# Five buffers for the sample group's state halves, another order on the sync queue and VectorE, and earlier staging of weights

**Profile.** The page is one execution under the profiler, slowest core; times in us unless marked ns, Lnnn a source line. Parts: engine busy times, 40 slices in busy tenths (PEclk is TensorE's granted clock), DMA queues, the critical chain, the costliest instruction groups (busy, mean ns, idle before and its releaser), DMA issues.

```text
span 1042.2 us, 19879 instructions; the slowest of 8 cores (1018.2 to 1042.2 us)
## 1 busy us (share of the span) xinstructions
PE 893.6 (86%) x6883; PEld 540.6 (52%) x6959; DVE 445.8 (43%) x676; ACT 433.3 (42%) x776; POOL 290.0 (28%) x305
## 2 busy tenths in 40 slices
PE   0569999999999972899999999998749987569996
PEld 0437676676776731554465456444424444334673
DVE  3466887877868742111241133113311235321321
ACT  2227877868878631331152134114512233211321
POOL 0014554655645530130031013002422015410120
PEclk9769999999999986899999999998978999979999
DMA  7963465467673498773567448834677745774792
GB/s 251 339 227 55 69 102 83 62 103 99 90 115 46 63 203 210 240 266 134 173 207 304 162 163 263 334 131 167 177 240 204 259 166 171 233 225 159 222 355 90
DMA packets 60484, 186.62 MB, mean 179 GB/s; under 512 B 4386, under 2 KB 38306, under 8 KB 45220
## 3 DMA queue, kind: packets, MB, share of 16 engines
q1 hardware_dynamic: 59540, 166.47, 47.9%
q0 software_dynamic: 848, 18.88, 15.4%
HBM read 186.38 MB, written 36.70 MB: 214 GB/s over the span
## 4 chain that ended last, share of the span: by engine, by line
PE 59%; DMA 16%; issue 7%; ACT 7%; DVE 5%; SPq 2%; POOL 1%; DVEq 0%; ACTq 0%; POOLq 0%
PE ps L883 22%; PE ps L863 18%; PE ps L604 9%; DMA wf<-w_in 5%; PE ps L780 5%; DMA nffn<-nffn 3%; DMA srs<-S0f 3%; DMA shs<-S0f 3%; DMA y<-Xb 1%; PE ps L608 1%; ACT hT L1210 1%; POOL Sr L510 1%; DVE rt L1002 1%; SPq L403 1%; DVE rt L1003 1%
## 5 line engine op out<-in xcount | busy, mean ns | idle before, releaser
L863 PE MATMUL ps<-h2T,wring 128*128 128x384 bf16 (+1 forms) x1536 | 257.0, 330 | 5.3 <-DVE S0f L1090 3.7
L883 PE MATMUL ps<-wring,aT 128*128 128x512 bf16 x1061 | 237.5, 379 | 1.8 <-issue 0.3
L579 POOL TENSOR_TENSOR aT<-rl 128x384 bf16<-128x384 f32 (+1 forms) x96 | 84.1, 876 | 456.8 <-ACT rl L1378 448.1
L863 PEld LDWEIGHTS ps<-h2T,wring 128*128 128x128 bf16 x1536 | 153.9, 101 | 95.5 <-issue 18.1
L883 PEld LDWEIGHTS ps<-wring,aT 128*128 128x128 bf16 x1088 | 105.9, 98 | 126.6 <-issue 1.1
L1378 ACT ACTIVATE rl<-ps 128x384 f32<-128x384 f32 (+1 forms) x192 | 89.6, 471 | 189.9 <-PE ps L863 189.4
L604 PE MATMUL ps<-hT,win 128*128 128x128 bf16 x2176 | 138.2, 224 | 27.1 <-ACT hT L1210 14.1
L604 PEld LDWEIGHTS ps<-hT,win 128*128 128x128 bf16 x2176 | 129.8, 101 | 35.1 <-issue 35.1
L608 PE MATMUL ps<-win,hT 128*128 128x512 bf16 x526 | 130.6, 393 | 14.8 <-DVE win L934 11.5
L1125 DVE TENSOR_TENSOR aT<-rl 128x384 bf16<-128x384 f32 (+1 forms) x96 | 59.4, 626 | 184.5 <-ACT rl L1378 184.5
L608 PEld LDWEIGHTS ps<-win,hT 128*128 128x128 bf16 x544 | 50.8, 100 | 71.9 <-issue 19.0
(11 more groups left out here) (125 smaller groups left out, 1038.2 us busy)
## 6 DMA issues: line engine op xcount, KB each, us to landing
wring<-wu_s SPq DMA_DIRECT2D x48, 1024.0 KB, 5.1
wring<-wd_s SPq DMA_DIRECT2D x48, 1024.0 KB, 7.8
wf<-w_in SPq DMA_DIRECT2D x16, 1024.0 KB, 11.1
xt<-x SPq DMA_DIRECT2D x17, 512.0 KB, 4.0
Xb<-x SPq DMA_DIRECT2D x17, 512.0 KB, 5.9
y<-Xb SPq DMA_DIRECT2D x17, 512.0 KB, 8.3
wu_s<-w_up POOLq DMA_DIRECT2D x8, 1024.0 KB, 12.8
wd_s<-w_down POOLq DMA_DIRECT2D x8, 1024.0 KB, 14.0
```

What stands on the lines that cost most here:

```text
L579: g.tensor_tensor(out=aT[:, f, 0:n], in0=rl[m % 4][:, 0:n], in1=rl[m % 4][:, 0:n], op=ALU.mult).then_inc(g_aT, 1)
L863: mm = pe.matmul(ps[bank][:, 0:n], lhsT=wup[w % NR][:, kc, (f % 4) * 128:(f % 4 + 1) * 128], rhs=h2T[:, kc, 0:n], start=kc == 0, stop=kc == 7)
L883: mm = pe.matmul(ps[2 * l + half], lhsT=aT[:, 4 * q + f, l * 128:(l + 1) * 128], rhs=wdn[w % NR][:, f, half * 512:(half + 1) * 512], start ...
```

**Starting point.**

| what | value |
|---|---|
| time, median of 3 runs (lowest to highest) | 1042.02 us (1041.81 to 1045.35) |
| profiled execution: its own time, span of the slowest core | 1043.81 us, 1042.2 us |
| spans of the 8 cores | 1018.2 to 1042.2 us |
| busy share PE / DVE / ACT / POOL | 86% / 43% / 42% / 28% |
| chain that ended last: PE, DMA, issue | 59%, 16%, 7% |
| DMA queues: sync queue, GpSimd's queue | 47.9%, 15.4% of 16 engines' span |
| state loads and stores, 512 KB, issue to landing, min / median / max | 3.9 / 7.8 / 10.9 us |

**Task.**

```python
def chunk_gla(q, k, v, log_g, s0):      # per chunk of 64 tokens, S is (dk, dv) per head
    ...
    def step(S, inp):
        ...
        o = jnp.einsum('bhts,bhsv->bhtv', A, vb) + jnp.einsum('bhtd,bhdv->bhtv', qb * jnp.exp(b), S)
        k_dec = kb * jnp.exp(b_last - b)
        S_new = S * jnp.exp(b_last[:, :, 0, :])[..., None] + jnp.einsum('bhsd,bhsv->bhdv', k_dec, vb)
        return S_new, o
    ...

def mixer(h, pos, s_ret, s_hg, w_in, ret_norm_w, hgrn_norm_w, lb, w_out):
    proj = h @ w_in                     # 1024 -> 4096: q, k, v, gate of both head groups
    ...
    o_r, s_ret_new = chunk_gla(rq, rk, rv, log_g_ret, s_ret)     # 4 retention heads, 128 x 128 states
    ...
    o_h, s_hg_new = chunk_gla(hq, k_in, v_in, log_f, s_hg)       # 4 HGRN2 heads, 128 x 128 states
    ...
    return o @ w_out, s_ret_new, s_hg_new

# prompt (zero states) and sample group (given states, 8 tokens each), the same weights:
    xp = xp + mp
    hp = rmsnorm(xp, norm_ffn_w[l])
    xp = xp + jnp.square(jax.nn.relu(hp @ w_up[l])) @ w_down[l]  # 1024 -> 4096 -> 1024
    y_prompt = rmsnorm(xp, final_norm_w)
# outputs: y of both groups, and the final states of both head groups for prompt and samples
```

**Patch.** The places `S0f` become five; the fifth lies where the prompt's final states `Sr` and `Sh` were, so its first load waits for their store. The load of unit `u + 4` is put ahead of the store of unit `u` on the sync queue, and waits for the store of `u - 1`, which was issued one piece earlier; before, it stood behind the store of `u` and waited for that. On VectorE the add of a state update is put ahead of the square that it followed. The rows of `y` are stored at piece 7 of a block and the rows of `x` loaded at piece 10; before, both were at piece 9. Staging issues two transfers per tile from tile 1 on, in place of one.

```diff
--- before.py
+++ after.py
@@ -123,6 +123,7 @@
         epst = A("epst", [1], F32)
         nmixT = A("nmixT", [8], F32)
         rowm = A("rowm", [16], F32)
+        at_S = A.at
         Sr = A("Sr", [4, 128], F32)
         Sh = A("Sh", [4, 128], F32)
         qkT = A("qkT", [8, 128], BF16)
@@ -174,11 +175,13 @@
         assert A1.at <= at_ogT + 8 * NT * 128 * 2
 
 
+
         A2 = Places(nc, at_ogT)
         S0f = [A2(f"S0f{k}", [8, 128], F32) for k in range(4)]
         S0b = [A2(f"S0b{k}", [8, 128], BF16) for k in range(2)]
         Vexp = [A2(f"Vexp{k}", [8, 128], BF16) for k in range(2)]
         assert A2.at <= at_ogT + 8 * 12 * 128 * 2
+        S0f.append(Places(nc, at_S)("S0f4", [8, 128], F32))
 
 
         A3 = Places(nc, at_win)
@@ -282,8 +285,8 @@
 
         a_c = sem("a_c")
 
-        d_s0 = [sem(f"d_s0_{k}") for k in range(4)]
-        d_s1 = [sem(f"d_s1_{k}") for k in range(4)]
+        d_s0 = [sem(f"d_s0_{k}") for k in range(5)]
+        d_s1 = [sem(f"d_s1_{k}") for k in range(5)]
         a_s0b = sem("a_s0b")
         g_vx = sem("g_vx")
         p_os = sem("p_os")
@@ -379,12 +382,15 @@
 
                 h, half = u // 2 % 4, u % 2
                 src = (sret, shg)[u // 8]
-                if u >= 4:
-                    sp.wait_ge(d_s1[u % 4], 16 * (u // 4))
+                if u >= 5:
+                    sp.wait_ge(d_s1[u % 5], 16 * (u // 5))
+                elif u == 4:
+
+                    sp.wait_ge(d_st, 32)
                 elif u == 0:
 
                     sp.wait_ge(p_pm, 9)
-                sp.dma_start(out=S0f[u % 4], in_=src[8 * half:8 * half + 8, h, :, :].rearrange("j p v -> p j v")).then_inc(d_s0[u % 4], 16)
+                sp.dma_start(out=S0f[u % 5], in_=src[8 * half:8 * half + 8, h, :, :].rearrange("j p v -> p j v")).then_inc(d_s0[u % 5], 16)
 
             def store_state(u):
                 h, half = u // 2 % 4, u % 2
@@ -393,7 +399,7 @@
                     sp.wait_ge(a_s1, u + 1)
                 else:
                     sp.wait_ge(v_s1, u - 7)
-                sp.dma_start(out=dst[8 * half:8 * half + 8, h, :, :].rearrange("j p v -> p j v"), in_=S0f[u % 4]).then_inc(d_s1[u % 4], 16)
+                sp.dma_start(out=dst[8 * half:8 * half + 8, h, :, :].rearrange("j p v -> p j v"), in_=S0f[u % 5]).then_inc(d_s1[u % 5], 16)
 
             def load_x(b):
                 for l, i in enumerate(BLOCKS[b]):
@@ -446,25 +452,26 @@
                     sp.dma_start(out=shp.rearrange("h p v -> p h v"), in_=Sh).then_inc(d_st, 16)
                 b, k = divmod(n, 16)
                 if n == 16 * SAMPLE[0] - 8:
-                    for u in range(4):
+                    for u in range(5):
                         load_state(u)
                 for half in range(2):
 
 
                     u = n - 16 * SAMPLE[half] - 7
                     if 0 <= u < 8:
+                        if u >= 1 and 8 * half + u + 4 < 16:
+                            load_state(8 * half + u + 4)
                         store_state(8 * half + u)
-                        if half == 0 or u < 4:
-                            load_state(8 * half + u + 4)
-                if k == 9:
-                    if b >= 1:
-                        store_y(b - 1)
-                    if b + 1 < NB:
-                        load_x(b + 1)
+                    if u == 8 and half == 0:
+                        load_state(12)
+                if k == 7 and b >= 1:
+                    store_y(b - 1)
+                if k == 10 and b + 1 < NB:
+                    load_x(b + 1)
             store_y(NB - 1)
             sp.wait_ge(d_st, 32)
-            for k in range(4):
-                sp.wait_ge(d_s1[k], 64)
+            for k in range(5):
+                sp.wait_ge(d_s1[k], 16 * len(range(k, 16, 5)))
             for k in range(2):
                 sp.wait_ge(d_y[k], 16 * sum(len(b) for b in BLOCKS[k::2]))
 
@@ -543,10 +550,9 @@
                     normed_hg(j)
                 if i == 0:
                     g.wait_ge(v_win, 16)
-                    stage(17)
                 else:
-                    stage(i - 1)
-            stage(16)
+                    stage(2 * i - 2)
+                    stage(2 * i - 1)
 
             def expanded(u, k):
 
@@ -1083,15 +1089,15 @@
             def sample_states(u, k):
 
                 h, half = u // 2 % 4, u % 2
-                v.wait_ge(d_s0[u % 4], 16 * (u // 4 + 1))
+                v.wait_ge(d_s0[u % 5], 16 * (u // 5 + 1))
                 v.wait_ge(a_s0b, u + 1)
                 v.wait_ge(p_us, 2 * u + k + 1)
-                st = S0f[u % 4][:, 4 * k:4 * k + 4, :]
+                st = S0f[u % 5][:, 4 * k:4 * k + 4, :]
                 v.tensor_tensor(out=st, in0=st, in1=PS4(7), op=ALU.add if u < 8 else ALU.subtract).then_inc(v_us, 1)
                 if u >= 8 and k == 1:
                     v.wait_ge(v_us, 2 * u + 2)
                     evec = heads(B2[0])[:, h, :].rearrange("p (j e) -> p j e", e=8)[:, 8 * half:8 * half + 8, 7]
-                    v.tensor_tensor(out=S0f[u % 4], in0=S0f[u % 4], in1=bc_last(evec, 128), op=ALU.mult).then_inc(v_s1, 1)
+                    v.tensor_tensor(out=S0f[u % 5], in0=S0f[u % 5], in1=bc_last(evec, 128), op=ALU.mult).then_inc(v_s1, 1)
 
 
             def residual(b, l):
@@ -1156,9 +1162,9 @@
                 if b == 1:
                     v.wait_ge(d_mc2, 16)
                 for f in range(0, 32, 2):
-                    squared_relu(b, f)
                     if b in SAMPLE and f >= 2:
                         sample_states(8 * SAMPLE.index(b) + (f - 2) // 4, f // 2 % 2 ^ 1)
+                    squared_relu(b, f)
                     if b >= 1 and f in (0, 4, 8) and f // 4 < len(BLOCKS[b - 1]):
                         normed_result(b - 1, f // 4)
                 if b in SAMPLE:
@@ -1337,17 +1343,17 @@
             copy_vph(NT - 1)
 
             def sample_cast(u):
-                a.wait_ge(d_s0[u % 4], 16 * (u // 4 + 1))
+                a.wait_ge(d_s0[u % 5], 16 * (u // 5 + 1))
                 if u >= 2:
                     a.wait_ge(p_os, u - 1)
                 else:
 
                     a.wait_ge(p_pm, 12)
-                a.activation(out=S0b[u % 2], in_=S0f[u % 4], func=AF.Copy).then_inc(a_s0b, 1)
+                a.activation(out=S0b[u % 2], in_=S0f[u % 5], func=AF.Copy).then_inc(a_s0b, 1)
 
             def sample_decay(u):
                 a.wait_ge(v_us, 2 * u + 2)
-                a.activation(out=S0f[u % 4], in_=S0f[u % 4], func=AF.Copy, scale=GAM[u // 2] ** 8).then_inc(a_s1, 1)
+                a.activation(out=S0f[u % 5], in_=S0f[u % 5], func=AF.Copy, scale=GAM[u // 2] ** 8).then_inc(a_s1, 1)
 
 
             def norm2(b, l):
```

**Estimate beforehand.** TensorE was taken to bound the kernel almost everywhere, except in the sample blocks' up phases and the transition to block 0. Sum: 1042 - 46 - 20 = 976 us, range 960 to 1002.

**Effect.** New time over old: 0.953, so faster.

The changed kernel takes 993.62 us (median of 4 runs, 990.55 to 997.07) against 1041.96 us for the kernel before, timed beside it: a ratio of 0.953, 95% interval 0.9489 to 0.957, or 48 us less. The profiled execution took 990.55 us; its slowest core is core 7 with 989.0 us.

What follows compares the result with a forecast made beforehand.

Steps and rivals of the forecast that it cites:

- Sample blocks: Up phases of the two sample blocks: store's flight overlaps the next piece, adds stop waiting for squares; 46 us won.
- The adds: Up phases of the sample blocks: adds behind the squares held TensorE for 17.1 us; the add no longer waits.
- DMA pressure: Sample up phases: 51 us of DMA work is what is left, nearly filling a phase shortened to about 57 us.
- Transition: Mixer to block 0: staging in pairs ends well before the mixer; some 35 us still needed, 20 us of 57 go.
- a way to be slower: Mixer: staging asks about 1.1 of DMA engines, GpSimd or x rows held; 55 us lost, 45 won: 1052 us; slower 0.04.

**Why the time fell in the predicted range, and which parts of the prediction failed.**

The main cause of the 48 us is the up phases of the two sample blocks. In the median core they took 161.4 us together before and 111.8 us after, 50 us less, and outside them the sum changed by under 2 us. Three edits share that gain, and each is needed: the earlier state loads, the earlier adds, and the new places of the `y` and `x` rows.

The prediction took 46 us for these phases and 20 us for the transition from 1042 us, which gave 976 us. The first term came and the second did not. The range up to 1002 us was wide enough for the loss of a whole term, so that the time of 993.62 us lies in it says little for the second step.

- **Sample blocks: 46 us forecast, 50 us measured in the median core (51 us between the slowest cores).** The prediction said that the sync queue stored a unit, waited until the store had landed and only then loaded the next one, and that with five places the store's flight would overlap the next piece. That held: the queue's waits for state stores fell from 99.3 to 32.7 us and TensorE's for casts from 28.7 to 5.7 us. With four places and the load behind its own store put back, the up phases took 30 us longer and the kernel 1027.7 us.
- **Part of it was the clock, which the prediction gave no term.** The forecast took its 46 us out of 55 us of TensorE's idle time. Between the slowest cores the idle time of both phases, up to the first down matmul, fell by 41 us, from 57.2 to 16.1 us. The other 10 us came from TensorE's busy time, 109.4 us before and 99.2 us after: the granted clock of these stretches stood at 0.84 and 0.88 before and at 0.97 after, so with fewer waits TensorE spent less of the time at 1.2 GHz. That the sum of the two came near 46 us is in part luck.
- **The adds.** The prediction also counted the adds that stood behind the squares, 17.1 us of waits. With the squares put first again the kernel took 1016.65 us, its up phases 23 us more, and TensorE's waits for adds rose from 10.4 to 32 us. In the trace before, some adds held TensorE at other lines, under other names (5.0, 3.7 and 2.3 us at lines 811, 863 and 807), so the one row of 17.1 us told too little.
- **What it left out: the rows.** The prediction gave no time to the new places of the `y` and `x` rows. With both together at piece 9 again the kernel took 1012.04 us, its up phases 19 us more. The reason stands in the trace before, in the sync queue's own waits: 12.9 us in two waits for `y` rows to land, with state loads and weight pieces behind them in the queue. The term came near its size in spite of that because it was taken from TensorE's idle time as a whole, and not from the two waits alone.
- **The parts do not add.** In up phases of the median core, taken back one at a time, loads, adds and rows cost 30, 23 and 19 us, 72 us for a gain of 50. Rows alone (with the staging in pairs, which is over by then) won 14 us of the 50; adds on top of rows 5 more, loads on top of rows 13 more, and both 36. Two kernels with other staging and the same code in these phases gave 117 us instead of 111.8, so each of these figures can be off by some 6 us: the 5 us cannot be told from nothing, but that the parts exceed the whole stands. A reading that fits, and that no run shows by itself: loads and adds run side by side in each unit, so as long as one of them is late it hides most of what the other gave.
- **DMA pressure.** The prediction's length of about 57 us per phase came from 51 us of DMA work that has to fit in it. The phases of the slowest core took 56.1 and 59.2 us at a DMA share of 0.78, which is 44 and 46 us of DMA work; the share in the down phase behind the first one rose from 0.67 to 0.95. So the length was right, and the reason for it was not shown: the length is TensorE's own work of 49.8 and 49.4 us and waits of 16.1 us in both phases together, for casts and adds.
- **Transition: 20 us forecast, about nothing measured.** This step failed. The prediction said that staging in pairs ends before the mixer and so frees the transition, and its sum put the cost of the denser staging to the mixer at nothing. The first half is so: the norm weights landed in 10.5 us instead of 34.2 us, and the stretch from mixer to block 0 shrank from some 46 to 21 us. But the mixer grew by 23 us, its end moving from near 375 to 397.9 us in the slowest cores. With one transfer per tile put back the kernel took 998.78 us (ratio to the kernel before 0.956, interval 0.9508 to 0.9611, against 0.9489 to 0.957 with pairs), so pairs are worth nothing that can be told from zero. A pace between the two, three transfers per two tiles, took 988.39 us (0.9424 to 0.949) and started block 0 at 410.4 us in the median core, against 418.6 with pairs and 416.5 with single transfers.
- **The mixer's loss had been seen as a risk, with the wrong carrier.** As a way to be slower the prediction named a demand of 1.1 of the DMA engines, and thought of GpSimd or the rows of `x` being held, for 55 us. The rows of `x` did land late, 12.3 us in the median and 41.3 us at most (before 4.0 and 17.6), but ScalarE's waits for them stayed at 25 us; they are loaded ahead into two buffers. What was held was TensorE's instruction stream. Seven pauses of together 17.6 us lie whole multiples of 256 instruction records apart, and each ends about a microsecond after a 16 KB packet of the instruction queue. With one transfer per tile there is one such pause, of 0.7 us. The rest of the 23 us goes with the clock: in four stretches of 19 us around such pauses the granted clock was 0.91 instead of 1.00 before, so a part of each ran at 1.2 GHz. By that mean a stretch ran some 3.4 us at the lower level and lost 1.7 us, 7 us in all (an estimate from the granted clocks).

The Trainium skill, "Runtime: NRT & Kernel Launch", section "Instruction fetch mechanics", says that an engine's sequencer loads its instructions in blocks of 16 KiB (256 instructions) by a DMA queue of its own, and that the cost of crossing a block is mostly hidden. The trace agrees on the block (59 packets, 0.97 MB in the run, and the 256 records). It disagrees on the cost at seven crossings in core 7's mixer, where staging kept the DMA engines full: 0.6 to 4.2 us each, and up to 7.0 us in core 0. The skill's "DMA: Bandwidth & Descriptors", section "Issuing engines are not separate DMA queues", says that transfers started by ScalarE, SyncE or GpSimd run on the same 16 engines and interleave. In this trace the instruction queue's packets came late beside staging transfers that took 87% of these engines' time.

What stays open: why an instruction packet can be held so long. With three transfers per two tiles the mean load falls, yet a pause of 8.1 us came. That it is the back-to-back pair and not the mean load was not tried with the same bytes in smaller pieces spread over a tile. Nor do full DMA engines alone do it: where the sync queue's transfers filled them, at shares of 0.98 and 0.99 (386 to 419.2 us) and 0.95 (762.7 to 816.7 us), core 7 crossed four such places (402, 766, 791 and 814 us) without a pause. There TensorE took 16 to 25 us for 256 records, against about 10 in the mixer with single transfers; whether that slack or the other queue spared it was not tried.

**What to carry to other kernels.**

On a queue that handles its list in order, list its own waits as well as those of the bound engine: a wait for one transfer to land holds all that stands behind it, here 12.9 us of the sync queue that no row of TensorE's waits named. When several late events meet in one step, expect each edit alone to give little and each one taken back to cost much; size the gain by the idle time of the whole phase, and look at the clock there as well. That data are loaded ahead does not make traffic under a busy phase free: look for pauses without a named cause at even spacing, and try a slower pace, which here won 8 us at the start of block 0.

**What the runs showed of the hardware that was not expected.**

TensorE stopped for its instructions where staging transfers kept the DMA engines full in the mixer. At a staging load of 52% over 171 us, with one transfer per tile, its unnamed pauses in the slowest core were at most 0.2 us before the change; with only the staging put back (49%) the longest was 0.7 us. At 87% they were up to 4.2 us, all at multiples of 256 records from one another. With three transfers per two tiles a single pause reached 8.1 us. In two stretches after the mixer in which the sync queue's transfers took 95% or more of the engines, there was no such pause.
